# A pitch of 1056 bytes for the rows of in_hi and in_lo

### Which function is being tuned?

```python
def swiglu(h, w_gate, w_up, w_down):
    return (jax.nn.silu(h @ w_gate) * (h @ w_up)) @ w_down
...
    for i in range(DEPTH):           # first block
        x = x + 0.5 * swiglu(rmsnorm(x, ffn1_norm[i]), ffn1_w_gate[i], ffn1_w_up[i], ffn1_w_down[i])
        h = rmsnorm(x, mix_norm[i])
        ...
        x = x + jnp.concatenate([o, o_mem], axis=-1) @ w_out[i]
        x = x + 0.5 * swiglu(rmsnorm(x, ffn2_norm[i]), ffn2_w_gate[i], ffn2_w_up[i], ffn2_w_down[i])
...
    for l in range(DEPTH):           # second block
        proj = x @ w_in[l]
        ...
        mix = (gate_a * y_ret + gate_b * y_ml) @ w_out[l]
        x = _layer_norm(DEEPNORM_ALPHA * x + mix, ln1_g[l], ln1_b[l])
        gu = x @ w_gate_up[l]
        hidden = jax.nn.silu(gu[..., :D_FF_2]) * gu[..., D_FF_2:]
        x = _layer_norm(DEEPNORM_ALPHA * x + hidden @ w_down[l], ln2_g[l], ln2_b[l])
```

### Which lines change?

Rows of 264 elements.

The two tiles get rows of 264 elements (1056 bytes), of which the first 256 are used; the two tiles of 32 bytes go. The base of in_hi comes to lie 32 bytes lower, that of in_lo 352 bytes higher, and the tiles declared behind them 704 bytes higher. Two instructions that wrote a pair of rows as one run of 512 elements now write it as two rows of 256.

```diff
         x = sb("x", [P, DT, T])
-        sb("pad_in", [P, 8])
-        in_hi = sb("in_hi", [P, 12, T], F32R)
-        in_lo = sb("in_lo", [P, 12, T], F32R)
-        sb("pad_params", [P, 8])
+        in_hi_all = sb("in_hi", [P, 12, T + 8], F32R)
+        in_lo_all = sb("in_lo", [P, 12, T + 8], F32R)
+        in_hi, in_lo = in_hi_all[:, :, 0:T], in_lo_all[:, :, 0:T]
         params = sb("params", [P, NPARAM])
...
-                act.activation(flat(hi), hidden, ACT.Copy).then_inc(ffn_hh, 1)
+                act.activation(hi[:, :], pair(hidden), ACT.Copy).then_inc(ffn_hh, 1)
...
-                dve.tensor_tensor(flat(lo), hidden, flat(hi).bitcast(F32), ALU.subtract).then_inc(ffn_hl, 1)
+                dve.tensor_tensor(lo[:, :], pair(hidden), hi[:, :].bitcast(F32), ALU.subtract).then_inc(ffn_hl, 1)
```

### What does the profiler show before the change?

The page is one execution under the profiler, slowest core; times in us unless marked ns, Lnnn a source line. Parts: engine busy times, 40 slices in busy tenths (PEclk is TensorE's granted clock), DMA queues, the critical chain, the costliest instruction groups (busy, mean ns, idle before and its releaser), DMA issues.

```text
span 2139.3 us, 39735 instructions
## 1 busy us (share of the span) xinstructions
PE 2072.3 (97%) x16726; PEld 2017.7 (94%) x16748; DVE 1277.7 (60%) x1144; ACT 1030.1 (48%) x975; POOL 120.3 (6%) x83
## 2 busy tenths in 40 slices
PE   7999999999999998899999999999998999999997
PEld 6999998999999997699999999999998999999996
DVE  6556655655665667456557556755445666665445
ACT  5445645534443366344436454544345563545343
POOL 4000000100100002020000001010001000001001
PEclk9999999999999999899999999999999999999999
DMA  6555443455465544035545344435553443554452
GB/s 252 198 192 177 166 170 118 162 193 190 163 217 182 191 163 155 37 139 206 195 176 197 138 158 158 178 123 212 180 192 120 159 162 136 187 186 158 177 194 80
DMA packets 51562, 360.32 MB, mean 168 GB/s; under 512 B 5632, under 2 KB 7808, under 8 KB 8320
## 3 DMA queue, kind: packets, MB, share of 16 engines
q1 hardware_dynamic: 50768, 355.18, 45.8%
q0 software_dynamic: 688, 3.60, 0.5%
HBM read 357.71 MB, written 1.05 MB: 168 GB/s over the span
## 4 chain that ended last, share of the span: by engine, by line
PE 92%; DVE 4%; ACT 2%; issue 1%; POOL 0%; DMA 0%; ACTq 0%; SPq 0%; DVEq 0%; POOLq 0%
PE ps L236 25%; PE ps L237 25%; PE ps L238 25%; PE ps L283 2%; PE ps L285 2%; PE ps L284 2%; PE ps L272 1%; DVE wlo L232 1%; PE ps L267 1%; PE ps L268 1%; PE ps L585 1%; ACT whi L227 1%; PE ps L1486 1%; PE ps L1478 1%; DVE in_lo L440 1%
## 5 line engine op out<-in xcount | busy, mean ns | idle before, releaser
L232 DVE TENSOR_TENSOR wlo<-raw,whi 128x2048 fp32r<-128x2048 f32 x335 | 783.0, 2339 | 520.0 <-ACT whi L227 519.0
L236 PE MATMUL ps<-in_hi,whi 128*128 128x256 f32 x3708 | 1050.5, 283 | 10.8 <-DVE wlo L232 4.9
L237 PE MATMUL ps<-in_lo,whi 128*128 128x256 f32 x3708 | 1039.2, 280 | 0.0
L238 PE MATMUL ps<-in_hi,wlo 128*128 128x256 f32 x3708 | 1038.5, 280 | 0.0
L227 ACT ACTIVATE whi<-raw 128x2048 fp32r<-128x2048 f32 x335 | 638.4, 1908 | 238.3 <-PE ps L238 214.0
L236 PEld LDWEIGHTS ps<-in_hi,whi 128*128 128x128 f32 x3708 | 701.9, 189 | 18.6 <-issue 5.3
L237 PEld LDWEIGHTS ps<-in_lo,whi 128*128 128x128 f32 x3708 | 702.3, 189 | 2.1 <-issue 1.4
L238 PEld LDWEIGHTS ps<-in_hi,wlo 128*128 128x128 f32 x3708 | 701.9, 189 | 0.0
L236 PE MATMUL ps<-h_hi,whi 128*128 128x256 f32 x960 | 270.9, 282 | 0.0
L237 PE MATMUL ps<-h_lo,whi 128*128 128x256 f32 x960 | 269.8, 281 | 0.0
L238 PE MATMUL ps<-h_hi,wlo 128*128 128x256 f32 x960 | 269.4, 281 | 0.0
(11 more groups left out here) (251 smaller groups left out, 1728.9 us busy)
## 6 DMA issues: line engine op xcount, KB each, us to landing
raw<-in_slots SPq DMA_DIRECT2D x335, 1024.0 KB, 4.8
ws<-in_mem_t POOLq DMA_DIRECT2D x2, 1024.0 KB, 8.5
consts<-in_consts SPq DMA_DIRECT2D x1, 1600.0 KB, 13.2
consts<-in_consts POOLq DMA_DIRECT2D x1, 1472.0 KB, 6.7
x<-in_x_t SPq DMA_DIRECT2D x1, 1024.0 KB, 7.6
y_t<-x SPq DMA_DIRECT2D x1, 640.0 KB, 3.4
y_t<-x SPq DMA_DIRECT2D x1, 384.0 KB, 3.7
params<-in_params SPq DMA_DIRECT2D x1, 105.0 KB, 14.5
```

The costliest lines, as they stand in the source:

```text
L232: dve.tensor_tensor(wlo[:, j], raw[:, j], whi[:, j].bitcast(F32), ALU.subtract).then_inc(lo_ready, 1)
L236: pe.matmul(out, whi[:, j, o:o + n], hi, start=start, stop=False, skip_group_check=True)
L237: pe.matmul(out, whi[:, j, o:o + n], lo, start=False, stop=False, skip_group_check=True)
L238: return pe.matmul(out, wlo[:, j, o:o + n], hi, start=False, stop=stop, skip_group_check=True)
```

### How fast was the old version?

| | |
|---|---|
| time, median of 3 runs | 2140.39 us |
| time of the profiled execution | 2141.11 us |
| span of the profile | 2139.3 us |
| TensorE busy with matmuls | 2072.3 us (97%), 16726 matmuls |
| TensorE busy with weight loads | 2017.7 us (94%), 16748 loads |
| VectorE busy | 1277.7 us (60%) |
| ScalarE busy | 1030.1 us (48%) |
| mean granted TensorE clock | 0.99 |

### What was expected?

The prediction took TensorE's pace to bound the kernel: 1854 triples x 5.3 ns = 9.8 us, about 92% of it reaching the end, so 9 us slower than 2140 us, 2149 us, range 2130 to 2160 us.

### What happened to the run time?

Run time went up by 0.67%.

The changed kernel takes 2154.56 us (median of 4 runs, 2153.17 to 2157.39) against 2140.43 us before: 14.1 us more, a ratio of 1.0067 with a 95% interval of 1.0055 to 1.0079. The profiled execution took 2153.98 us, its span is 2152.2 us, 12.9 us longer than before.

The account below looks back on a forecast made before the run.

Parts of the forecast that it names:

- only TensorE's pace can move the time: Whole kernel: no instruction removed, matmuls 92% of the chain that ended last, waits only 10.8 us over 3708 instances.
- 92% as the sum took it: End of the sum: about 92% of the 9.8 us reaches the end, so 9 us slower.
- the start of the streamed row, 32 bytes past a multiple of 64, is what counts: Streamed in_hi rows: the start shifted by 32 bytes makes a triple 5.3 ns cheaper than rows without such a pad.
- odd rows keep 350 ns and even rows go to 355 ns: Half of the 3708 triples lose the shift and go from 350 to 355.3 ns: 9.8 us.
- The rival that was named: All 3708 triples: new distances to the weights better, 5.3 ns less each, 20 us gone, about 2121 us; faster chance 0.20.

### Why the prediction came out on the right side, and what it had wrong

The main cause of the 14 us is the pace of TensorE's triples, the three matmuls (whi with hi, whi with lo, wlo with hi) that each weight tile takes with a row. Before, every row of in_hi and in_lo starts 32 bytes past the weights (mod 256), and a triple takes 350 ns; with the pitch of 1056 the eight rows that meet a slot of weights step through all eight distances, in steps of 32 bytes, and a triple takes 355 ns on average. Over 3708 triples the trace shows 15.5 us for it, of which 4.1 us are won back by other triples and 1.5 us added by the rest. TensorE running alone, with no other engine at work, shows the same pair of paces for the two layouts (350.1 and 355.1 ns).

- That only TensorE's pace can move the time, since no instruction goes or comes and waits ahead of its main group are only about 11 us: right. The waits were 12.3 us after, and the longer starts-to-starts of the matmuls account for all 12.9 us by which the span grew. So the whole of it reached the end, and not 92% as the sum took it.
- That the start of the streamed row, 32 bytes past a multiple of 64, is what counts: this is the step that failed. With the rows left in place and only the weights moved up by 32 bytes, triples on in_hi went from 350 to 360 ns and the kernel took 2162.1 us; TensorE alone, with only its weights moved by as much, showed the same 10 ns. What counts is the distance between the two. The evidence misled: h_hi, the tile of hidden values that was taken for one without the shift, starts 32 bytes past a multiple of 64 as well, but 224 past the weights. Its 355 ns, and the 355 ns of the form that streams the weights past in_hi (a distance of -32, again 224 mod 256), are just what TensorE alone shows at 224.
- That odd rows keep 350 ns and even rows go to 355 ns, 1854 x 5.3 ns = 9.8 us: mis-sized for that reason. No row keeps hi and lo both at distance 32, so it is not half of the 3708 triples that lose: they lose about 5 ns on average over all of them. That would be 18.5 us; the trace has 15.5 us. Part of the gap is that some stretches ran above 350 ns already before (five slots in a row, 1.29 ms into the trace, at 353 ns).
- Not seen: the tiles behind move by 704 bytes, so h_hi and h_lo go from distance 224 to 160, and their triples went from 355 to 352 ns, a gain of 2.3 us. TensorE alone took 356 ns at 160, so the distance alone does not explain this gain. The triples that stream whi and wlo past held rows of in_hi and in_lo, whose distances now differ from row to row too, gained another 1.8 us. Both hide part of the loss.
- The rival that was named, that the distance to the weights counts and the new distances might be better, had the right mechanism and the wrong sign: measured one at a time with hi and lo alike, the eight distances took 350 to 360 ns, and none was better than the old one, 32 bytes.

So 2149 us was forecast from the wrong address, the row's own start in place of its distance from the weights, and 2154.6 us was measured. That the forecast came this near is partly luck: too few triples were taken to slow down, and the gains that were not seen made up for some of the rest. The contention itself, whether the two reads meet in one part of the memory, was not observed; shown is that the distance between them changes the pace, and that the changed distances of in_hi and in_lo cost the 15.5 us.

### What carries over to other kernels?

Where matmuls with fresh weights follow each other without waits, the place of the streamed tile relative to the weight tile is a tuning parameter of a few per cent: here 350 to 360 ns a triple, or 35 us of 2140 us between two fixed distances, 32 and 0 bytes (the kernel before with its shift of 32 bytes taken out took 2174.8 us). Giving each row another distance mixes good and bad ones (355 ns here); it was better to keep a good distance for all rows, with a pitch that is a multiple of 256 bytes. A pace found with TensorE alone is to be measured again in the kernel: it held for in_hi at 0 and 32 bytes, but h_hi ran at 352 ns at 160 bytes and at 340 ns at 192, where TensorE alone had first shown 356 and 353 ns. And a tile moved by an added pad moves all tiles behind it: look at their pace too before the change is judged.

### What did the hardware show that was not expected?

- The pace of weight-loading matmuls depends on the distance of the two operands in memory, repeating every 256 bytes, with no other engine at work: 360.0, 350.1, 353.3, 359.9, 360.0, 356.0, 353.3 and 355.0 ns a triple for 0 to 224 bytes in steps of 32. The clock is not the reason: it was granted at 1.00 of full (the 2.4 GHz level) in the stretches at 350 ns and at 360 ns alike. The Trainium skill, in "TensorE: Matmul & The Clock Gate", section "Step-by-step: what each phase is for", says that the engine has two independent read ports and that loading the next weights takes no read bandwidth from the running matmul. These runs do not bear this out in full: with only the weights moved by 32 bytes the pace changed by 3%, though how the two reads meet was not observed.
- With a weight load for each matmul of 256 columns, the fastest rhythm here was 340 / 3 = 113.3 ns a matmul and the slowest 360 / 3 = 120 ns. The same page of the Trainium skill, section "Back-to-back issue gap", gives about N / 2.4 + 2.5 ns for an isolated warm matmul of N columns, by which an estimate for 256 columns is 109.2 ns, and says that in a stream of weight loads and matmuls both set the spacing. The trace agrees with the latter in that no setting came down to the estimate.
- One layout can run in two steady rhythms, both at a granted clock of 1.00: with TensorE alone at distance 192 the same addresses took 353.3 ns a triple early in a run and 340.0 ns when repeated at its end; at distance 32 the first setting of a run took 353.3 ns and two later ones 350.1 ns. In the whole kernel with the weights moved up by 32 bytes, h_hi and h_lo at distance 192 ran at 340 ns, and at distance 160, where TensorE alone always showed 356 ns, the changed kernel ran at 352 ns. What picks the rhythm stays open; 340 ns for in_hi was not tried in the kernel.
